# Gathers of 8 KB expert rows: pairs released by every second landing in place of each by the landing two before

## The chip, the cores and the metric

The kernel runs as one program on the 8 cores of one Trainium2 chip. Cores don't exchange data; each computes 64 of the 512 output tokens. The time is the device time of the slowest core, in microseconds (us).

## What is computed

One decoder layer on 512 tokens of width 1024: two token mixers (an RWKV-7 scan and latent attention) behind one input projection, a residual, and then the part that matters here, a layer of product-key experts. Cut to that part:

```
def peer_ffn(hn, ...):
    q = (xt @ peer_w_query)                       # 8 heads, two half queries each
    sc = einsum(q, peer_sub_keys); top 16 of each half; top 16 of their 256 sums
    expert_idx, gates                             # 8 heads x 16 picks = 128 experts per token
    u = peer_u[idx]
    act = gelu(einsum("td,ted->te", x_blk, u))    # a dot product per pick
    return einsum("te,ted->td", g * act, peer_v[idx])
out = h + peer_ffn(rms_norm(h))
```

Each token reads 128 rows of `peer_u` and 128 of `peer_v`, chosen by the data.

## The kernel before, in words

Token blocks of 64 are dealt out so that an odd core has a late block and an even core an early one. The mixers of a late block need all tokens before it, so there are two programs: "late" (odd cores, a window of T = 512 tokens) and "early" (even cores, a window of 256). Both run `phase_trunk` (the mixers) and then `phase_peer` (the experts), with the same work in `phase_peer` for either.

In `phase_peer` the 64 tokens take two groups of 64 partitions, four heads in each, so that 64 picks (`PICKS`) remain per partition. Pick j is one indirect DMA that POOL issues (L1875): 128 partitions each fetch one row of 8 KB from `peer_uv`, in which a row of `peer_u` and the same row of `peer_v` lie side by side, 1,048,576 bytes in all. Picks 62 and 63 (`WHOLE` = 62) are fetched in halves instead, by four DMAs of half that size (L1881), which come last in POOL's program.

The rows go to 19 buffers (`NROWS`) in turn. For pick j VectorE waits for the landing and forms the dot product (L1848), ScalarE applies the Gelu (L1750), VectorE makes a 128x64 weight matrix (L1841), and TensorE adds weight times row into PSUM (L1710). When that is done, `row_used` counts up and the buffer is free. After pick 63 the sums are copied out and stored.

POOL's program is a plain loop over j. Ahead of gather j it waits for the index (`picks_ready`), from j = 19 on for the buffer (`row_used`), and, in the early program alone (`paced`), for the landing of an earlier gather. Since a core's POOL runs in order, a wait ahead of gather j also holds all later ones. The wait stands ahead of the test for `WHOLE`, so it is made for j = 62 and 63 too, and what it waits for there holds the four halves:

```
for j in range(PICKS):
    ...
    if paced and j >= NROWS:
        landing, at_least = row_slot(j - IN_FLIGHT)
        pool.wait_ge(row_ld[landing], at_least)
    if j < WHOLE:
        pool.indirect_dma_start(...).then_inc(row_ld[s], 16)
```

The late program has no such wait; there a gather goes out as soon as its buffer is free.

Of the kernel before, what the change touches and what calls it, by code (L numbers as in the profile page):

```python
# [26 lines left out]
T = 512  # L27
# [1572 lines left out]
def phase_peer(nc, k, io):  # L1600
# [17 lines left out]
    early = [k.view(kb, [2 * D]) for kb in (0, 8, 56, 64, 72, 80, 98, 138, 154.25, 178.25)]  # L1618
    rows = early + [k.view(kb, [2 * D]) for kb in (106, 122, 90, 162.25, 114, 146.25, 130, 186.25, 170.25)]
    NROWS = len(rows)  # L1620
    paced, IN_FLIGHT = k.window < T, 2
    ps = k.ps
    fold = k.const("fold_twice")[:, 0:C]
    iota = k.const("iota").unsqueeze(1).unsqueeze(1)
    with nc.Block() as block:  # L1625
# [12 lines left out]
        def row_slot(j):  # L1638
            return j % NROWS, 16 * (j // NROWS + 1)
# [215 lines left out]
        @block.gpsimd  # L1855
        def _(pool):
            for j in range(PICKS):
                if j == 0:
                    pool.wait_ge(picks_ready, 1)
                if j == TOPK // 2:  # L1860
                    pool.wait_ge(picks_ready, 2)
                if j and j % TOPK == 0:
                    pool.wait_ge(picks_ready, j // TOPK + 2)
                s, _ = row_slot(j)
                if j == len(early):
                    pool.wait_ge(q_done, HL)
                if j == NROWS - 1:
                    pool.wait_ge(sc_done, HL)
                if j >= NROWS:
                    pool.wait_ge(row_used, j - NROWS + 1)  # L1870
                if paced and j >= NROWS:
                    landing, at_least = row_slot(j - IN_FLIGHT)
                    pool.wait_ge(row_ld[landing], at_least)
                if j < WHOLE:
                    pool.indirect_dma_start(rows[s], None, io["peer_uv"], bass.IndirectOffsetOnAxis(ap=index[:, j:j + 1], axis=0)).then_inc(row_ld[s], 16)  # L1875
            halves = io["peer_uv"].rearrange("n (s d) -> (n s) d", s=2)
            pool.wait_ge(split_ready, 1)
            for side in range(2):
                for n in range(SPLIT):
                    s, _ = row_slot(WHOLE + n)  # L1880
                    pool.indirect_dma_start(rows[s][:, side * D:(side + 1) * D], None, halves, bass.IndirectOffsetOnAxis(ap=split_index[:, side, n:n + 1], axis=0)).then_inc(v_ld[n] if side else row_ld[s], 16)  # L1881
# [164 lines left out]
```

## Time and profile before

| | |
|---|---|
| median of 3 runs | 473.75 us (473.32 to 474.52) |
| profiled execution, its own time | 475.55 us |
| its span on the slowest core (core 4, early) | 473.7 us |
| spans of the early cores 0, 2, 4, 6 | 472.5, 469.7, 473.7, 472.8 us |
| spans of the late cores 1, 3, 5, 7 | 462.6, 461.7, 459.4, 459.2 us |

The span runs from the first to the last instruction of a core; 1.85 us of the profiled execution lie outside core 4's. The four even cores run the early program and end last. All times below are counted from the start of the core's own span.

### The profile page before, as it was taken

How to read it: one execution, taken by the hardware profiler on the slowest of the kernel's cores; microseconds unless marked ns; L12 is line 12 of the kernel's file. 1: busy time of each engine (PE TensorE's matmuls, PEld its weight loads, DVE VectorE, ACT ScalarE, POOL GpSimd, SP SyncE). 2: the span in 40 equal slices, each digit the busy share in tenths (PEclk: the TensorE clock that was granted, in tenths of full speed). 3: DMA queues.
4: the chain of work that ended last, by engine and by line, in shares of the span. 5: the costliest groups of instructions: out<-in, count | busy, mean ns of one | idle time of the engine just before them, and what ended most of it. 6: DMA issues, size and time to landing. Idle time of an engine off the chain costs nothing.

```text
span 473.7 us, 6840 instructions; the slowest of 8 cores (459.2 to 473.7 us)
## 1 busy us (share of the span) xinstructions
PE 303.9 (64%) x2542; PEld 141.0 (30%) x2542; DVE 247.6 (52%) x644; ACT 119.8 (25%) x329; POOL 110.3 (23%) x135
## 2 busy tenths in 40 slices
PE   3486977888899986868640964544545555545454
PEld 1365755776555443334220211000000000000000
DVE  0357659775686533117999983333333333333333
ACT  0449685446754122012121110000000000000000
POOL 1281000017400000001760003333323333333330
PEclk9998788979999999979955795555555555555556
DMA  3953454236533889994999997888888999999864
GB/s 78 274 185 109 138 147 130 82 99 192 136 90 88 189 201 408 415 421 202 295 338 331 340 374 248 272 259 255 259 272 248 259 255 261 254 273 263 261 221 158
DMA packets 20840, 109.91 MB, mean 232 GB/s; under 512 B 2752, under 2 KB 4256, under 8 KB 10688
## 3 DMA queue, kind: packets, MB, share of 16 engines
q0 software_dynamic: 9504, 67.11, 46.1%
q1 hardware_dynamic: 10880, 42.09, 28.2%
q8 instruction: 23, 0.38, 0.3%
q10 hardware_dynamic: 416, 0.20, 0.2%
q14 instruction: 17, 0.14, 0.1%
HBM read 109.03 MB, written 0.26 MB: 231 GB/s over the span
## 4 chain that ended last, share of the span: by engine, by line
DMA 40%; issue 5%; PE 4%; POOL 4%; DVE 2%; another core or an unknown queue 0%; POOLq 0%; DVEq 0%
DMA arena<-in_peer_uv_dram,arena 40%; POOL arena L1875 3%; PE ps L1710 2%; PE ps L1654 1%; PE ps L1682 0%; POOLq L1625 0%; POOL arena L1881 0%; DVE arena L1775 0%; PE ps L1664 0%; DVE arena L1774 0%; DVE arena L1768 0%; DVE arena L1841 0%; DVE arena L1853 0%; PE ps L1675 0%
## 5 line engine op out<-in xcount | busy, mean ns | idle before, releaser
L1710 PE MATMUL ps<-arena 128*64 128x512 f32 x256 | 112.6, 978 | 113.4 <-DVE arena L1841 113.3
L1848 DVE CUSTOM_DVE_ANT_0 arena<-arena 128x1024 f32<-128x1024 f32 x64 | 78.4, 1225 | 117.2 <-DMA arena<-in_peer_uv_dram,arena 117.0
L1875 POOL DMA_INDIRECT arena<-in_peer_uv_dram,arena x62 | 74.4, 1200 | 253.9 <-DVE arena L1797 99.0
L1710 PEld LDWEIGHTS ps<-arena 128*64 128x64 f32 x256 | 20.4, 191 | 205.7 <-issue 205.7
L1750 ACT ACTIVATE arena<-arena 128x1 f32<-128x1 f32 x64 | 13.0, 203 | 199.1 <-DVE arena L1848 199.1
L481 PE MATMUL ps<-arena 128*128 128x65 f16 (+2 forms) x408 | 35.9, 250 | 9.0 <-DVE arena L1218 7.2
L481 PEld LDWEIGHTS ps<-arena 128*128 128x128 f16 (+1 forms) x408 | 28.6, 105 | 17.9 <-issue 10.4
L1585 POOL TENSOR_TENSOR arena<-arena,consts 128x256 f32<-128x256 f32 x20 | 14.4, 751 | 70.7 <-PE ps L530 59.8
L1218 DVE SCALAR_TENSOR_TENSOR arena<-arena 128x1024 f16<-128x1024 f32 (+1 forms) x18 | 20.7, 1149 | 12.9 <-ACT arena L975 12.8
L1841 DVE TENSOR_SCALAR arena<-consts,arena 128x64 f32<-128x64 f32 x64 | 19.9, 311 | 0.0
L975 ACT ACTIVATE arena<-arena 128x1024 f16<-128x1024 f32 (+1 forms) x18 | 17.6, 976 | 2.1 <-DMA arena<-in_w_in_dram 2.0
L1654 PE MATMUL ps<-arena 128*64 128x512 f32 x64 | 16.4, 658 | 0.0
L829 PE MATMUL ps<-arena 128*64 128x512 f32 x64 | 15.6, 602 | 1.2 <-DMA arena<-in_w_gate_dram 1.2
L622 PE MATMUL ps<-arena 64*64 64x64 f32 x576 | 13.8, 226 | 3.3 <-ACT arena L1158 2.2
L499 PE MATMUL ps<-arena 128*128 128x256 f32 x48 | 12.9, 429 | 4.4 <-DVE arena L1229 4.4
L622 PEld LDWEIGHTS ps<-arena 64*64 64x64 f32 x576 | 11.0, 134 | 11.8 <-DVE arena L1446 6.2
L1093 ACT ACTIVATE arena<-arena 64x128 f32<-64x128 f32 x40 | 12.3, 308 | 2.6 <-DVE arena L1383 1.9
L499 PEld LDWEIGHTS ps<-arena 128*128 128x128 f32 x48 | 10.1, 218 | 6.8 <-DVE arena L1229 5.4
L1446 DVE TENSOR_TENSOR arena<-ps,arena 128x256 f32<-128x256 f32 x16 | 6.7, 416 | 9.5 <-PE ps L622 9.2
L1158 ACT ACTIVATE arena<-ps 128x256 f32<-128x256 f32 x20 | 7.7, 384 | 11.7 <-PE ps L622 10.2
L925 PE MATMUL ps<-arena 128*64 128x256 f32 (+1 forms) x48 | 7.3, 454 | 4.0 <-DMA arena<-in_mla_w_o_dram 2.2
L1664 PE MATMUL ps<-consts,arena 128*128 128x64 f32 x32 | 5.3, 318 | 7.1 <-ACT arena L1735 6.2
(332 smaller groups left out, 418.8 us busy)
## 6 DMA issues: line engine op xcount, KB each, us to landing
arena<-in_w_in_dram SPq DMA_DIRECT2D x18, 512.0 KB, 4.1
arena<-in_w_gate_dram SPq DMA_DIRECT2D x16, 512.0 KB, 5.5
arena<-in_w_q_dram SPq DMA_DIRECT2D x8, 1024.0 KB, 21.6
arena<-in_w_out_dram SPq DMA_DIRECT2D x8, 512.0 KB, 16.6
arena<-in_mla_w_o_dram SPq DMA_DIRECT2D x4, 512.0 KB
arena<-in_rw_w_o_dram SPq DMA_DIRECT2D x4, 512.0 KB
arena<-in_peer_uv_dram,arena POOLq DMA_INDIRECT x66, 7.4
arena<-in_xT_dram SPq DMA_DIRECT2D x4, 256.0 KB, 8.3
```

Source lines behind the costliest of these rows:

```text
L481: last = pe.matmul(ps[0:m, bank_of(name), 0:cols.stop - cols.start], w[:, part_of(name), f, 0:m], xs[:, f, cols], start=f == 0 and w is w_ ...
L499: last = pe.matmul(whole(bank_of(TILES[n])), ring[n % NRAW][:, f], xw[:, f], start=f == 0, stop=f == KT - 1)
L622: last = pe.matmul(ps[out, bank_ + b, i * C:(i + 1) * C], stationary[rows, s_at + q], moving[rows, m_at + q], start=True, stop=True)
L829: last = pe.matmul(ps[HALF[b], 6 + side], xo[:, f], w_gate[f][:, at_:at_ + T], start=f == 0, stop=f == KT - 1)
L975: act.activation(w_hi[:, part_of(name), :, 0:tile_m(name)], tile_raw(name), ACT.Copy, scale=SCALE).then_inc(w_hi_ready, 1)
L1218: dve.scalar_tensor_tensor(w_lo[:, part_of(name), :, 0:m], tile_raw(name), SCALE, w_hi[:, part_of(name), :, 0:m], ALU.mult, ALU.subtract). ...
L1585: pool.tensor_tensor(group(dst, g), group(AabT, g), level_mask(f"level{level}_t", slice(0, P), GP), ALU.mult).then_inc(level_ready, 1)
L1654: last = pe.matmul(ps[HALF[b], 1 + l % 2], hwT[:, i, HALF[b]], k.w_q[l][b][:, i], start=i == 0, stop=i == 3)
L1710: last = pe.matmul(ps[HALF[b], 5 + b], weights[:, j % 4], rows[s][:, D + b * T:D + (b + 1) * T], start=False, stop=j == PICKS - 1)
L1841: dve.tensor_scalar(weights[:, j % 4], fold, acts[:, j:j + 1], gates[:, j:j + 1], ALU.mult, ALU.mult).then_inc(weight_ready, 1)
L1848: dve.tensor_tensor_reduce(junk, rows[s][:, 0:D], xrep, 1.0, 0.0, ALU.mult, ALU.add, dots[:, j:j + 1]).then_inc(dot_done, 1)
L1875: pool.indirect_dma_start(rows[s], None, io["peer_uv"], bass.IndirectOffsetOnAxis(ap=index[:, j:j + 1], axis=0)).then_inc(row_ld[s], 16)
```

## The change

In the early program the landing that gather j (j from 19 to 63) waits for is j - 2 for even j, as before, and j - 3 for odd j. So an odd gather waits for the same landing as the even one ahead of it:

| j | 19 | 20 | 21 | 22 | 23 | ... | 60 | 61 | 62 | 63 |
|---|---|---|---|---|---|---|---|---|---|---|
| waits for the landing of, before | 17 | 18 | 19 | 20 | 21 | ... | 58 | 59 | 60 | 61 |
| now | 16 | 18 | 18 | 20 | 20 | ... | 58 | 58 | 60 | 60 |

Instructions and their order are the same on every engine; on POOL of the early program the waits of the odd j change, and nothing in the late program.

```
-    paced, IN_FLIGHT = k.window < T, 2
+    paced = k.window < T
...
-                    landing, at_least = row_slot(j - IN_FLIGHT)
+                    landing, at_least = row_slot(j - 2 - j % 2)
                     pool.wait_ge(row_ld[landing], at_least)
```

## Rows read from the trace of the kernel before

**Rows 1.** Span and mean granted TensorE clock, slowest late and slowest early core.

```profile
core 1: 462.6 us, clock 0.857
core 4: 473.7 us, clock 0.744
```

**Rows 2.** Chain that ended last on core 4, share of the span by engine.

```profile
DMA 40%; issue 5%; PE 4%; POOL 4%; DVE 2%; another core or an unknown queue 0%; POOLq 0%; DVEq 0%
```

**Rows 3.** POOL of core 4: start, duration, instruction [idle before <-releaser], 283 to 459 us.

```profile
283.56 1.29 POOL L1875 DMA_INDIRECT arena<-in_peer_uv_dram,arena  x1 [34.00 <-PE ps L1710]
286.87 1.30 POOL L1875 DMA_INDIRECT arena<-in_peer_uv_dram,arena  x1 [2.02 <-DMA arena<-in_peer_uv_dram,arena]
...
416.11 1.30 POOL L1875 DMA_INDIRECT arena<-in_peer_uv_dram,arena  x1 [3.74 <-DMA arena<-in_peer_uv_dram,arena]
419.15 1.30 POOL L1875 DMA_INDIRECT arena<-in_peer_uv_dram,arena  x1 [1.74 <-PE ps L1710]
424.08 1.30 POOL L1875 DMA_INDIRECT arena<-in_peer_uv_dram,arena  x1 [3.64 <-DMA arena<-in_peer_uv_dram,arena]
427.29 1.30 POOL L1875 DMA_INDIRECT arena<-in_peer_uv_dram,arena  x1 [1.91 <-PE ps L1710]
432.13 1.30 POOL L1875 DMA_INDIRECT arena<-in_peer_uv_dram,arena  x1 [3.53 <-DMA arena<-in_peer_uv_dram,arena]
435.37 1.30 POOL L1875 DMA_INDIRECT arena<-in_peer_uv_dram,arena  x1 [1.94 <-PE ps L1710]
440.22 1.30 POOL L1875 DMA_INDIRECT arena<-in_peer_uv_dram,arena  x1 [3.56 <-DMA arena<-in_peer_uv_dram,arena]
444.01 1.30 POOL L1875 DMA_INDIRECT arena<-in_peer_uv_dram,arena  x1 [2.48 <-DMA arena<-in_peer_uv_dram,arena]
448.31 1.30 POOL L1875 DMA_INDIRECT arena<-in_peer_uv_dram,arena  x1 [3.01 <-DMA arena<-in_peer_uv_dram,arena]
451.45 1.30 POOL L1875 DMA_INDIRECT arena<-in_peer_uv_dram,arena  x1 [1.84 <-PE ps L1710]
458.05 1.19 POOL L1881 DMA_INDIRECT arena<-in_peer_uv_dram,arena  x1 [5.31 <-PE ps L1710]
```

**Rows 4.** Chain that ended last on core 4 near 448 us: start, us, what.

```profile
447.59 0.72 issue
448.31 5.79 DMA arena<-in_peer_uv_dram,arena
```

**Rows 5.** Dot products on VectorE of core 4: picks 18, 60 and 61.

```profile
286.13 1.23 DVE L1848 CUSTOM_DVE_ANT_0 arena<-arena 128x1024 f32<-128x1024 f32 x1 [1.85 <-DMA arena<-in_peer_uv_dram,arena]
...
454.12 1.23 DVE L1848 CUSTOM_DVE_ANT_0 arena<-arena 128x1024 f32<-128x1024 f32 x1 [1.96 <-DMA arena<-in_peer_uv_dram,arena]
...
457.20 1.22 DVE L1848 CUSTOM_DVE_ANT_0 arena<-arena 128x1024 f32<-128x1024 f32 x1 [1.62 <-DMA arena<-in_peer_uv_dram,arena]
```

**Rows 6.** POOL of core 0, its first two gathers (as rows 3).

```profile
222.12 1.18 POOL L1875 DMA_INDIRECT arena<-in_peer_uv_dram,arena  x1 [100.00 <-DVE arena L1797]
223.61 0.94 POOL L1875 DMA_INDIRECT arena<-in_peer_uv_dram,arena  x1 [0.30 <-issue]
```

**Rows 7.** Those two gathers, the source line's view of each: time to landing.

```profile
DMA to landing us min/median/max: 6.9/6.9/6.9
...
DMA to landing us min/median/max: 7.8/7.8/7.8
```

**Rows 8.** Core 0 by stretches; the last three columns are granted clock, DMA share, GB/s.

```profile
222.00:224.00 2.00, 1.78 (x12) 0.90 (x14) 1.83 (x8) 0.55 (x2) 1.57 (x2) 0.70 0.00 0
```

**Rows 9.** Core 4 by stretches, columns as in rows 8.

```profile
250.00:270.00 20.00, 9.80 (x32) 2.93 (x32) 19.30 (x52) 3.42 (x12) 0.00 (x0) 0.61 0.99 338
290.00:440.00 150.00, 73.07 (x148) 11.99 (x148) 54.59 (x112) 7.50 (x37) 47.67 (x37) 0.50 0.91 261
```

**Rows 10.** Core 1 by stretches, columns as in rows 8.

```profile
250.00:270.00 20.00, 15.30 (x70) 6.92 (x68) 3.34 (x8) 1.93 (x5) 0.00 (x0) 0.83 1.01 337
290.00:440.00 150.00, 89.53 (x240) 17.47 (x240) 102.12 (x253) 16.05 (x70) 61.17 (x56) 0.67 1.01 392
```

## The prediction, made before the changed kernel was run

> **What bounds the kernel now.** I read the spans first. Core 4, an early core, ends at 473.7 us, and the latest late core, core 1, at 462.6 [rows 1]: the early cores set the time, and the late ones have 11.1 us to spare. Then the chain of work that ended last on core 4: 40% of the span is DMA [rows 2]. Then POOL's gathers in order of time [rows 3]. The first row shown is gather 19, the first that is paced, and 451.45 is gather 61; 43 paced gathers start in 167.9 us, one in 4.00 us. The releaser is a landing, or a TensorE row where that ended at about the same time: a buffer freed for gather j held pick j - 19, long used, so I take the landing in each case. The chain names the steps of one such link [rows 4]: 0.72 us from a landing to the start of the gather that waited for it, then the gather itself up to its own landing.
>
> So gather j + 2 starts one loop after gather j, where a loop is 0.72 us plus the time from issue to landing. Even and odd gathers form two chains side by side. The even chain has its start of gather 20 at 286.87 and of gather 60 at 448.31 [rows 3]: 20 loops in 161.44 us, 8.07 us each. Two gathers of 1,048,576 bytes per 8.07 us are 260 GB/s, and the stretch from 290 to 440 us shows 261 GB/s at a DMA share of 0.91 [rows 9].
>
> Is the loop long because the rings are full, or is it mostly latency? The alternating starts between 416 and 448 us answer this [rows 3]. There the gaps are 3.04 to 5.04 us in turn, over four rounds. If a gather had to queue for 4.0 us of service behind the last one, such gaps would even out in one round. The loops that begin after a wide gap (416.11, 424.08, 432.13, 440.22) take 7.97, 8.05, 8.09 and 8.09 us, mean 8.05; those after a narrow one (419.15, 427.29, 435.37) 8.14, 8.08 and 8.64, mean 8.29. A gather that finds its predecessor 1.8 us further on gains 0.24 us. The loop is nearly a constant.
>
> **The change, part by part.**
>
> *The wait of the odd gathers.* Even gather j still waits for gather j - 2. The even chain is therefore the same chain of the same loops as before; the odd gathers stop being a chain of their own and go out behind their even partner. Nothing waits for an odd landing on POOL any more. More bytes are queued after each release, but the next release comes only at the next even landing, so the rate stays at two gathers per loop: a third gather in flight is worth only what it does to the loop.
>
> *Size of the loop.* The trace has no paired gather in the paced stage, so I bound it. With its partner right behind it, an even gather follows the last odd gather by about 8.07 - 1.49 = 6.6 us instead of 4.0 (1.49 us is the gap between two issues with no wait [rows 6]). From below: core 0's first gather went into empty rings (no byte moved from 222 to 224 us [rows 8]) with a second 1.49 us behind, and landed after 6.9 us [rows 6, 7]: a loop of 7.62. The second landed at 231.4, 2.4 us after the first at 229.0, so an odd row is in about when the next even gather's bytes begin. From above: 8.29, the mean after narrow gaps, if the partner gets in the way as much as a close predecessor. I take 7.95, between the empty rings (7.62) and the wide gaps (8.05) and nearer to the latter, which were measured beside the late cores' full streams. That is 0.12 us x 20 loops = 2.4 us less; the bounds are 9.0 less and 4.4 more.
>
> The Trainium skill (DMA: Bandwidth & Descriptors, "Anatomy of one DMA — SWDGE (gpsimd) path") fits a transfer of this kind as a fixed 2.0 us plus its bytes at 436 GB/s, an estimate of 4.4 us here. With POOL's 1.3 us and the 0.72 us the loop would be 6.4 us by that page, and the even chain 33 us shorter. The empty rings' row, 6.9 us from issue to landing, does not agree, and the row decides.
>
> *The start.* Gather 19 waits for pick 16 and starts some us earlier, but it is odd. Gather 20 waits for pick 18 in both kernels (dot product at 286.13, gather at 286.87 [rows 3, 5]), so the even chain starts where it did: nothing gained, and the cover is that landing.
>
> *The end.* Before, the four half gathers start when gather 61 has landed: its dot product starts at 457.20 and the first half at 458.05, 0.85 us later [rows 3, 5]. Now j = 63 waits for gather 60, which landed by 454.12 [rows 5]. Gather 61 goes out right behind 60, at 449.8 rather than 451.45. So the halves start at 454.12 + 0.85 = 454.97, 3.1 us earlier, and what follows them (landing, dot products, matmuls, copies, store) moves with them. Their bytes lie behind gather 61's, which lands no sooner than 2.4 us after 60, at 456.5. A first byte took at least 1.9 us from the issue [rows 6, 8], so 456.9: no loss. If 61 still lands at 457.2, 0.3 us is lost.
>
> *Engines behind.* Rows now arrive two at a time, some 2.4 us apart. VectorE needs 1.23 us for a dot product [rows 5], so both are consumed before the next pair lands; nothing is queued at POOL behind the waits but the gathers themselves.
>
> *The sum.* Core 4: 473.7 - 2.4 - 3.1 = 468.2 us. With the 1.85 us around its span 470.05, against the profiled execution's own 475.55. The median of the runs shown, 473.75, is 1.8 us below that, which I take off: **468.3 us**. The two offsets all but cancel, so spans below can be read as times.
>
> *What the late cores pay.* From 250 to 270 us, unpaced, cores 4 and 1 moved 338 and 337 GB/s, 675 in all; in the paced stage 261 and 392, 653 in all [rows 9, 10]. What one kind gains seems to be taken from the other. At a loop of 7.95 an early core moves 264 GB/s, 3 more over 159 us, 0.5 MB; a late core at 392 GB/s makes that up in 1.2 us and ends at 463.8. Not on the path.
>
> **The rivals.**
>
> *1. The loop shrinks a lot and the late cores become the bound.* For it: the early DMA share of 0.91 and 261 GB/s against 338 unpaced [rows 9] leave room, and the empty rings are a sign. At a loop of 7.62 the early core ends at 473.7 - 3.1 - 9.0 = 461.6; it moves 275 GB/s, 14 more over 152 us, 2.1 MB, 5.4 us for core 1, which ends at 468.0. The two curves cross near a loop of 7.8, at about 465.5 us: less than that can't be had while the sum of the rates holds. The point from which it is no gain is core 1 losing all its 11.1 us, 4.35 MB over about 150 us, 29 GB/s: an early rate near 291 and a loop of 7.2. Below, the kernel is slower: at 6.9 (304 GB/s for 138 us, 6.1 MB, 15.5 us) 478 us.
>
> The Trainium skill (HBM Reference, "Specifications (TRN2)") says that the two cores of a domain share its bandwidth and that each gets about 358 GB/s with both streaming. That is the ground on which speeding up the early cores could cost the late ones; the sum of 653 to 675 GB/s agrees with a shared limit, though a little below the page's 716.
>
> *2. The partner slows the even gather.* The half of the engines that are done with an even gather start on the odd one and compete with the rest. For it: 8.64 us after a narrow gap; against it: the wide-gap loops, each with a successor only 3.0 to 3.2 us behind, are the shorter ones. The end's 3.1 us is used up at a loop of 8.07 + 3.1/20 = 8.22. At 8.29 the result is 475.0; at 8.4 it is 477.2.
>
> *3. The release does nothing at all* (loop unchanged, end alone): 473.7 - 3.1 = 470.6 us. This is the edge of my forecast rather than another case.
>
> **How the numbers follow.** Below 0.3% (1.4 us) a measurement of this kernel can't be told from no change, so "same" is 472.3 to 475.2. A loop of 7.6 to 8.15, which holds the forecast and rival 3 (465.5 to 472.2): 0.60. Rival 1 with a loop of 7.25 to 7.6 (468 to 472.3): 0.12, still faster; nearer the break-even, 472.3 to 475.2: 0.07; beyond: 0.05. Rival 2 up to 475.2: 0.08; beyond: 0.08. Faster 0.72, same 0.15, slower 0.13. The range starts at the crossing, 465.5, less 0.5 for scatter, and goes to 474.0, which takes in half of the cases of no change; that leaves out 2 in 10. The forecast's own range is 465.5 to 471.5.
>
> **What would show it.** In the profile after: POOL of an early core issues in pairs 1.2 to 1.5 us apart; starts of even gathers are 7.6 to 8.15 us apart, 7.95 by my choice; the stage from 290 to 440 us moves 258 to 275 GB/s; the first half gather starts 0.9 us after the dot product of pick 60 and not of 61; early cores end at 465 to 470, late ones at 462 to 466. The forecast is wrong if the even starts are under 7.25 us apart with the late cores last, or over 8.2, or if the halves wait for something else.

## The result, and the profile after

The changed kernel takes **469.33 us** (median of 10 runs) against 473.76 for the kernel before on the same chip: ratio 0.990, 95% interval 0.987 to 0.993. Faster, 1.0 us above the forecast of 468.3. The profiled execution took 469.12 us. In some executions of any of these kernels the cores of one die show a lower granted clock and the time is some per cent longer (492.43 us in one of the ten here); ratios, and medians over the runs compared, leave these out.

Spans and granted clock by core, which answer to [rows 1]:

```profile
core 0: 465.9 us, clock 0.751
core 1: 466.9 us, clock 0.864
...
core 4: 466.7 us, clock 0.747
...
core 6: 461.2 us, clock 0.762
core 7: 464.2 us, clock 0.858
```

The early cores have come down by 6 to 12 us and the late ones have gone up by 2 to 5 (core 1 from 462.6 to 466.9). They now end together; over the runs compared, the medians of the eight cores lie between 463.1 and 465.3, and the slowest core is a late one in four of nine. The page is therefore that of core 1 now, a late core, and its chain that ended last, the answer to [rows 2], is a different chain:

```profile
DMA 26%; PE 7%; DVE 6%; POOL 2%; another core or an unknown queue 2%; issue 2%; ACT 0%; DVEq 0%
```

POOL of core 4 (start, duration, instruction, idle before), the answer to [rows 3]:

```profile
280.34 1.29 POOL L1875 DMA_INDIRECT arena<-in_peer_uv_dram,arena  x1 [33.19 <-PE ps L1710]
286.20 1.29 POOL L1875 DMA_INDIRECT arena<-in_peer_uv_dram,arena  x1 [4.57 <-DMA arena<-in_peer_uv_dram,arena]
287.79 0.94 POOL L1875 DMA_INDIRECT arena<-in_peer_uv_dram,arena  x1 [0.30 <-issue]
293.95 1.30 POOL L1875 DMA_INDIRECT arena<-in_peer_uv_dram,arena  x1 [5.22 <-DMA arena<-in_peer_uv_dram,arena]
295.56 0.93 POOL L1875 DMA_INDIRECT arena<-in_peer_uv_dram,arena  x1 [0.30 <-issue]
...
442.61 1.30 POOL L1875 DMA_INDIRECT arena<-in_peer_uv_dram,arena  x1 [5.19 <-DMA arena<-in_peer_uv_dram,arena]
444.21 0.94 POOL L1875 DMA_INDIRECT arena<-in_peer_uv_dram,arena  x1 [0.31 <-issue]
450.98 1.19 POOL L1881 DMA_INDIRECT arena<-in_peer_uv_dram,arena  x1 [5.83 <-DMA arena<-in_peer_uv_dram,arena]
```

The pairs are there, 1.60 us apart. Gather 20 starts at 286.20 and gather 60 at 442.61: 20 loops of 7.82 us, where the kernel before had 8.07. On cores 0, 2 and 6 the same two starts give 7.84 to 7.89.

Dot products of core 4, the answer to [rows 5]: picks 18, 19 and 20, and then 60 and 61.

```profile
285.46 1.22 DVE L1848 CUSTOM_DVE_ANT_0 arena<-arena 128x1024 f32<-128x1024 f32 x1 [1.70 <-DMA arena<-in_peer_uv_dram,arena]
288.20 1.22 DVE L1848 CUSTOM_DVE_ANT_0 arena<-arena 128x1024 f32<-128x1024 f32 x1 [1.28 <-DMA arena<-in_peer_uv_dram,arena]
293.21 1.23 DVE L1848 CUSTOM_DVE_ANT_0 arena<-arena 128x1024 f32<-128x1024 f32 x1 [3.56 <-DMA arena<-in_peer_uv_dram,arena]
...
450.13 1.23 DVE L1848 CUSTOM_DVE_ANT_0 arena<-arena 128x1024 f32<-128x1024 f32 x1 [3.69 <-DMA arena<-in_peer_uv_dram,arena]
453.01 1.23 DVE L1848 CUSTOM_DVE_ANT_0 arena<-arena 128x1024 f32<-128x1024 f32 x1 [1.42 <-DMA arena<-in_peer_uv_dram,arena]
```

The first half gather starts at 450.98, 0.85 us after the dot product of pick 60 and 2.0 ahead of that of 61.

The stage from 290 to 440 us, core 4 and then core 1 (the last columns are granted clock, DMA share, GB/s), against [rows 9, 10]:

```profile
290.00:440.00 150.00, 75.89 (x156) 12.42 (x154) 55.54 (x114) 7.71 (x38) 42.42 (x38) 0.50 0.85 268
```

```profile
290.00:440.00 150.00, 88.00 (x250) 18.19 (x246) 100.62 (x246) 16.59 (x70) 63.70 (x56) 0.70 1.00 387
```

Core 4 moves 7 GB/s more than before and core 1 moves 5 less. The DMA share of core 4 fell, from 0.91 to 0.85, while it moved more: a busy share is no measure of the rate here.

### The profile page after: what moved, and what is told of

Its sections match the earlier page's. It is cut to its first block and busy times, and to the rows that moved or that the text cites. A ratio compares the mean times of both kernels' runs of the same rounds, so it can differ in the third digit from the quotient of the medians.

```text
span 466.9 us, 9309 instructions; the slowest of 8 cores (461.2 to 466.9 us)
## 1 busy us (share of the span) xinstructions
PE 354.1 (76%) x3778; PEld 162.3 (35%) x3778; DVE 301.8 (65%) x664; ACT 149.8 (32%) x331; POOL 123.5 (26%) x135
## 5 line engine op out<-in xcount | busy, mean ns | idle before, releaser
L1710 PE MATMUL ps<-arena 128*64 128x512 f32 x256 | 99.2, 871 | 65.5 <-DVE arena L1841 63.2
L1875 POOL DMA_INDIRECT arena<-in_peer_uv_dram,arena x62 | 68.2, 1101 | 183.3 <-DVE arena L1797 121.2
L481 PE MATMUL ps<-arena 128*128 128x65 f16 (+2 forms) x408 | 50.1, 281 | 5.2 <-DVE arena L1218 5.2
L1585 POOL TENSOR_TENSOR arena<-arena,consts 128x512 f32<-128x512 f32 x20 | 25.8, 1326 | 92.1 <-PE ps L530 74.7
L622 PE MATMUL ps<-arena 64*64 64x64 f32 x1152 | 22.5, 222 | 7.6 <-issue 5.2
L622 PEld LDWEIGHTS ps<-arena 64*64 64x64 f32 x1152 | 19.4, 134 | 20.3 <-issue 14.6
L499 PE MATMUL ps<-arena 128*128 128x512 f32 x48 | 22.3, 610 | 1.0 <-DVE arena L1229 1.0
L1446 DVE TENSOR_TENSOR arena<-ps,arena 128x512 f32<-128x512 f32 x16 | 10.9, 682 | 14.8 <-PE ps L622 14.6
L1158 ACT ACTIVATE arena<-ps 128x512 f32<-128x512 f32 x20 | 12.0, 598 | 22.4 <-PE ps L622 19.5
L1654 PE MATMUL ps<-arena 128*64 128x512 f32 x64 | 18.1, 716 | 0.0
L1093 ACT ACTIVATE arena<-arena 64x256 f32<-64x256 f32 x40 | 16.6, 415 | 3.9 <-DVE arena L1383 3.2
L829 PE MATMUL ps<-arena 128*64 128x512 f32 x64 | 16.8, 613 | 0.0
L611 PE MATMUL ps<-arena 64*64 64x64 f32 x400 | 10.3, 240 | 2.7 <-ACT arena L1087 1.1
L602 PE MATMUL ps<-arena 64*64 64x64 f32 x256 | 9.9, 221 | 2.4 <-DVE arena L1493 2.2
```

What stands on the lines that cost most here:

```text
L481: last = pe.matmul(ps[0:m, bank_of(name), 0:cols.stop - cols.start], w[:, part_of(name), f, 0:m], xs[:, f, cols], start=f == 0 and w is w_ ...
L499: last = pe.matmul(whole(bank_of(TILES[n])), ring[n % NRAW][:, f], xw[:, f], start=f == 0, stop=f == KT - 1)
L622: last = pe.matmul(ps[out, bank_ + b, i * C:(i + 1) * C], stationary[rows, s_at + q], moving[rows, m_at + q], start=True, stop=True)
L829: last = pe.matmul(ps[HALF[b], 6 + side], xo[:, f], w_gate[f][:, at_:at_ + T], start=f == 0, stop=f == KT - 1)
L1585: pool.tensor_tensor(group(dst, g), group(AabT, g), level_mask(f"level{level}_t", slice(0, P), GP), ALU.mult).then_inc(level_ready, 1)
L1654: last = pe.matmul(ps[HALF[b], 1 + l % 2], hwT[:, i, HALF[b]], k.w_q[l][b][:, i], start=i == 0, stop=i == 3)
```

## The experiments

Theory, called *rate for rate*: how many gathers are released per loop, and by whose landing, sets the early cores' rate; the end gains by itself; and what the early cores take beyond their old rate, the late ones lose. Rival, *bursts*: it is the issuing in pairs that costs the late cores. Below, "early (late) median" is the median of the spans of the early (late) cores over all runs compared. The kernel before has early medians of 470.6 to 471.2 and late ones of 461.5 to 462.1 on the chips of these runs.

**The end alone.** Against the kernel before:

```
-landing, at_least = row_slot(j - IN_FLIGHT)
+landing, at_least = row_slot(j - 2 - (j == PICKS - 1))
```

> Only the last wait is changed against the kernel before: gather j waits for j - 2 throughout, but j = 63 waits for pick 60, so that the four halves go out after the landing of pick 60 and not of 61. My theory (rate for rate: the loop of the paced gathers is the same, and the late cores lose only what the early ones take): even and odd starts stay 8.0 us per loop, the halves start some 3 us earlier, early cores end at 467 to 471 us and late ones at 459 to 463 as before; time 470.5, ratio 0.993. The rival (bursts: it is the issuing in pairs that costs the late cores) expects the same here, since nothing is paired.

Measured: 470.82 us, ratio 0.9945 (0.9912 to 0.9979). Early median 466.6, late 461.2. POOL of core 4 at the end, gathers 60 and 61 and the first half, and the dot products of picks 60 and 61:

```profile
443.44 1.29 POOL L1875 DMA_INDIRECT arena<-in_peer_uv_dram,arena  x1 [2.35 <-DMA arena<-in_peer_uv_dram,arena]
448.13 1.29 POOL L1875 DMA_INDIRECT arena<-in_peer_uv_dram,arena  x1 [3.40 <-DMA arena<-in_peer_uv_dram,arena]
451.40 1.18 POOL L1881 DMA_INDIRECT arena<-in_peer_uv_dram,arena  x1 [1.98 <-PE ps L1710]
```

```profile
450.55 1.23 DVE L1848 CUSTOM_DVE_ANT_0 arena<-arena 128x1024 f32<-128x1024 f32 x1 [1.70 <-DMA arena<-in_peer_uv_dram,arena]
454.47 1.23 DVE L1848 CUSTOM_DVE_ANT_0 arena<-arena 128x1024 f32<-128x1024 f32 x1 [2.46 <-DMA arena<-in_peer_uv_dram,arena]
```

The halves go out 0.85 us after pick 60's landing; 61 lands 3.9 us later. The early cores gain 4.0 us, more than the 3.1 read off core 4 before: between the dot products of picks 60 and 61 the kernel before has 3.1, 3.3, 3.1 and 4.7 us on cores 0, 2, 4 and 6, and this one 3.5 to 3.9. The late cores lose nothing.

**The loop alone.** Against the changed kernel:

```
-row_slot(j - 2 - j % 2)
+row_slot(j - 2 - (j % 2 if j < WHOLE else 0))
```

> The pairs of the changed kernel, but j = 63 waits for pick 61 again, so that the halves go out after the landing of gather 61. Rate for rate: even starts 7.85 us apart as in the changed kernel, halves about 2.9 us later than there, early cores 466 to 470 us, late ones 463 to 467; time 471, ratio 0.994 to the kernel before. If the loop's gain and the end's gain add up, this ratio and that of the end alone multiply to the changed kernel's 0.990 or a little less, as the late cores hold the changed kernel up. Bursts: the same early cores, late ones 463 to 467 as well.

Measured: 472.01 us, ratio 0.9942 (0.9913 to 0.9971). Early median 467.1, late 465.6: the early cores gain 3.5 us and the late ones lose 4.0. So the whole cost to the late cores comes with the loop and none with the end. The two ratios multiply to 0.989; the changed kernel has 0.990.

**Three chains.** Against the kernel before: `IN_FLIGHT` is 3, so every gather waits for j - 3.

> Every gather of the early cores waits for j - 3: three chains side by side in place of two. Rate for rate, with the loop mostly latency: three gathers per loop, the loop grows to 9.5 to 10.5 us since the rings fill, early rate 300 to 335 GB/s, early cores end at 440 to 452 us, late cores fall to 340 to 365 GB/s and end at 474 to 480: time 476, ratio 1.00 to 1.015, slower than the changed kernel by 5 to 10 us. A rival that says the rate follows the mean number in flight, which the pairs had already raised most of the way, expects an early rate of 270 to 285, early cores at 455 to 462 and a time of 466 to 470.

Measured: 480.74 us, ratio 1.013 (1.008 to 1.017). The stage from 290 to 400 us of core 4, then of core 5:

```profile
290.00:400.00 110.00, 68.89 (x144) 11.24 (x140) 51.49 (x106) 7.10 (x35) 45.17 (x35) 0.52 0.99 336
```

```profile
290.00:400.00 110.00, 59.37 (x166) 13.19 (x163) 74.17 (x195) 12.92 (x51) 50.88 (x46) 0.63 1.00 339
```

One more chain lifts the early cores close to the 338 GB/s of the unpaced stretch [rows 9]; they end at a median of 430 us, earlier than I expected, and the late ones at 477.5. With as many as three in flight at times, the pairs move 268. So the greatest number in flight does not set the rate; the rival of this run, which had 270 to 285 GB/s, is out.

**The second gather releases.** Pairs again, but even j waits for j - 1 and odd j for j - 2:

```
-row_slot(j - 2 - j % 2)
+row_slot(j - 1 - j % 2)
```

> Pairs released by the landing of the second gather of the last pair (even j waits for j - 1, odd j for j - 2): one chain of two gathers, never more than two in flight, as in the kernel before. My theory (the loop is latency, and what counts is how many gathers go out per loop and whose landing releases them): the loop becomes 0.72 us plus the time from the even issue to the odd landing, some 10 us; early rate 200 to 215 GB/s, early cores end at 505 to 525 us, late ones at 450 to 460 with over 400 GB/s; time 505 to 525. A rival, that the rate follows the greatest number in flight, expects the time of the kernel before, 470 to 476.

Measured: 529.64 us, ratio 1.113 (1.104 to 1.123); early median 525.5, late 460.0. On core 4 the early rate is 196 GB/s, and core 5 has 394:

```profile
290.00:440.00 150.00, 55.27 (x112) 9.08 (x112) 40.92 (x84) 5.68 (x28) 31.24 (x28) 0.50 0.61 196
```

```profile
290.00:440.00 150.00, 92.37 (x252) 19.44 (x252) 102.81 (x254) 17.00 (x72) 59.16 (x56) 0.67 1.00 394
```

At most two in flight, as in the kernel before, and 54 us slower than that on the same chip (475.35): the releasing landing is what counts. Its even gathers go out with nothing of their own core's in flight and land 6.8 us later (a core's mean over the pairs that start before 440 us is 6.8 to 6.9); the odd row follows 3.1 to 3.2 us behind, and the 0.76 us from that landing to the next gather's start complete the loop of 10.7. I had expected over 400 GB/s of the late cores, but they stay at 394 to 396, against 392 to 396 in the kernel before, although the early ones left 65 GB/s. The sums below show that this is no fixed ceiling of theirs.

**Pairs held back.** Three kernels put memsets of POOL and waits for them ahead of each even gather of the changed kernel, to bring pairs back to the old rate and so part the two theories. First 128x32:

```
+if j % 2 == 0 and j < WHOLE:
+    pool.memset(k.view(55, [32]), 0.0).then_inc(held, 1)
+    pool.wait_ge(held, j // 2 - 9)
```

> The changed kernel with a small memset of POOL and a wait for it ahead of each even gather, which holds each pair back by about 0.25 us (scratch memory that nobody reads), so that pairs run at about the old rate. Rate for rate: even starts 8.05 to 8.15 us apart, early rate 258 to 262 GB/s, early cores 468 to 472, and the late cores are back at 459 to 463 us with 392 to 396 GB/s; time 470.5, ratio 0.993. Bursts: the early cores as above but the late cores stay at 463 to 467 us and 385 to 390 GB/s, although the early rate is that of before.

Measured: 470.93 us, ratio 0.992 (0.988 to 0.996), early median 464.4, late 466.2, loops 7.80 to 7.99. Next to nothing was held: from landing to gather 0.80 us pass, where the changed kernel has 0.76 (the 0.72 of [rows 4] and two steps of 0.02 ahead of it). Then `[32]` became `[256]`:

> The held pairs again with a memset eight times as wide (128x256) ahead of each even gather: the narrow one ended within the 0.7 us that pass between a landing and the gather it releases, so it held nothing. This one should add some 0.17 us to each loop: even starts 8.0 us apart, the pace of the kernel before, with the pairs and the earlier halves of the changed one. Rate for rate: early rate 260 to 263 GB/s, late cores back at a median of 461 to 462 us (392 to 400 GB/s), early cores at 466 to 468, time 470.5. Bursts: early cores the same, late cores still at 464 to 465 us and 390 GB/s.

Measured: 470.14 us, ratio 0.988 (0.983 to 0.994), early median 463.9, late 465.3, loops 7.80 to 7.91, and again 0.80 us from landing to gather: not held either. Then two such memsets, each waited for:

> The pairs held by two 128x256 memsets one after the other, each waited for, ahead of every even gather: one memset and its wait took 0.8 us from landing to gather where the plain release takes 0.72, so the second should really delay, by some 0.45 us. Even starts 8.25 to 8.4 us apart, early rate 250 to 255 GB/s, below that of the kernel before. Rate for rate: late cores at a median of 460 to 462 us and 395 to 400 GB/s; early cores at a median of 473 to 475 (464 and 20 loops of 0.45), time 478. Bursts: the late cores stay at 464 to 465 us and 390 GB/s though the early cores move less than before.

Measured: 471.61 us, ratio 0.993 (0.990 to 0.996), early median 465.8, late 466.1. This one did hold. The chain of core 4:

```profile
295.34 0.02 issue
295.37 0.02 POOLq L1874
295.38 0.07 issue
295.45 0.32 POOL arena L1877
295.77 0.05 issue
295.82 0.31 POOL arena L1877
296.13 0.04 issue
296.18 0.02 POOLq L1874
296.19 0.21 issue
296.41 6.62 DMA arena<-in_peer_uv_dram,arena
```

The gather goes out 1.07 us after the landing instead of 0.76, but it lands in 6.6 us; over all pairs in 6.8 to 6.9, where the changed kernel has 7.1 to 7.2. The loop stays at 7.84 to 7.98 and the early rate at 262 to 268 GB/s. So a delay of some 0.3 us costs nothing. The reading that fits, and that no run here tests by itself, is that in the changed kernel an even gather waits that long in the rings (the DMA engines' queues) behind the odd one of the pair before, which lands only 3.0 to 3.1 us after its partner. As the rate did not come down, these three runs leave *bursts* open.

**Free halves.** The kernel before without a wait for a landing at j = 62 and 63:

```
-if paced and j >= NROWS:
+if paced and NROWS <= j < WHOLE:
```

> The kernel before, but the waits for a landing end with j = 61, so that the four halves go out right behind gather 61 and wait for their buffers alone. Rate for rate: paced stage as before (8.0 us per loop, early 262, late 397 GB/s), halves start 5 to 6 us earlier than before, early cores 465 to 466 us (median 470.6 in the kernel before), late ones 461 to 462: time 469, ratio 0.990 to 0.993. If the last rows' landings are the limit instead, the gain stops at that of the end alone, 0.9945.

Measured: 469.78 us, ratio 0.987 (0.981 to 0.993), early median 465.0, late 461.3. The early cores gain 6.2 us without a pair in the kernel, and the late ones lose nothing. The whole gain of the changed kernel (ratio 0.990) can thus be had without its pairs; the intervals overlap, so which of the two is faster stays open.

**Pairs and free halves.** The same edit on the changed kernel:

> The changed kernel with free halves: no wait for a landing at j = 62 and 63. Rate for rate: early cores earlier by 2 to 3 us, at a median of 461 to 462; the late ones no earlier, 464 to 465, so the time is theirs: 468 to 469, ratio 0.987 to 0.990, not better than the changed kernel by more than 0.3%. If the early cores had still set the changed kernel's time, it falls with them, to 466 to 467.

Measured: 471.70 us, ratio 0.991 (0.988 to 0.995). Spans:

```profile
core 4: 459.5 us, clock 0.753
core 5: 470.2 us, clock 0.850
core 6: 459.4 us, clock 0.766
core 7: 468.1 us, clock 0.856
```

Early median 462.1, late 467.0, and a late core was the slowest in every run compared. What the early cores still gained was worth nothing.

**The changed kernel again,** on the chip of the pairs held twice, of the run just above and of the last run below:

> The changed kernel itself, beside the others on one chip: ratio 0.990 to the kernel before within its interval, early and late medians both at 464 to 465 us.

Measured: 470.86 us, ratio 0.992 (0.989 to 0.995), early median 464.6, late 465.8.

**Half the pairs, free halves.** Against the changed kernel, the free halves and

```
-row_slot(j - 2 - j % 2)
+row_slot(j - 2 - (j % 2 if j < 40 else 0))
```

> A try at a version that beats both: pairs up to gather 39, the old wait for j - 2 from 40 to 61, and free halves. Rate for rate: half of the loop's gain (1.7 us on the early cores, 2 us off the late ones) and all of the halves': early cores at 463 to 464 us, late ones at 463, so that neither kind waits for the other; time 467 to 468, ratio 0.985 to 0.988, a little under the changed kernel's 0.990. If the late cores lose by the issuing in pairs rather than by rate the result is the same within 1 us, as pairs stand in half of the stage.

Measured: 468.35 us, ratio 0.986 (0.980 to 0.991), early median 464.6, late 462.7. And once more beside the changed kernel:

> Pairs up to gather 39 and free halves once more, now beside the changed kernel: early cores at a median of 464, late ones at 462.5; time 0 to 2 us below the changed kernel's. If the difference seen between chips was chance, the two are equal within 0.3%.

Measured: 468.58 us, ratio 0.988 (0.984 to 0.991), early median 464.6, late 464.1. It has the lowest times seen, 2.3 us under the changed kernel on the same chip. It came out ahead in both series, but its intervals overlap those of the changed kernel and of the free halves alone.

**The sum of the rates.** Early and late rate from 290 to 420 us, averaged over the cores of either kind and added, in GB/s:

| | early | late | sum |
|---|---|---|---|
| before | 261.5 | 398 | 659.5 |
| end alone | 261.5 | 397.3 | 658.8 |
| free halves | 261.3 | 397.5 | 658.8 |
| changed | 268.5 | 390.8 | 659.3 |
| loop alone | 267.8 | 390.3 | 658.0 |
| changed, again | 267.5 | 388.5 | 656.0 |
| pairs, free halves | 267.3 | 387.5 | 654.8 |
| second gather releases | 196.3 | 395.3 | 591.5 |

In the four kernels with pairs at 267 to 269 GB/s, the early cores gain 6 to 7 GB/s and the late ones lose 7 to 11; the sum is lower by 0 to 5. How much is rate for rate depends on the stretch. The late cores issue their last gathers between 404 and 414 us, so the window above takes in the tail of their stream. From 300 to 360 us, with that stream full, the averages are:

| | early | late | sum |
|---|---|---|---|
| before | 263.3 | 407.3 | 670.5 |
| end alone | 262.3 | 405.8 | 668.0 |
| free halves | 265.8 | 405.0 | 670.8 |
| changed | 267.0 | 393.0 | 660.0 |
| changed, again | 267.3 | 390.8 | 658.0 |
| second gather releases | 202.8 | 399.5 | 602.3 |

Here the late cores lose 12 to 17 GB/s where the early ones gain 1 to 5; the other kernels with pairs at this pace have late rates of 388 to 393 too. And beside pairs at 203 GB/s they move less than beside unpaired gathers at 262 to 266, where rate for rate would give them at least as much. The half pairs show the same within one execution. From 300 to 360 us, paired, their late cores have 393 and 392 GB/s (first and second run); from 370 to 400 us, no longer paired, 405 and 398, while the early rate falls from 270 to 263. In the kernel before the late rate falls between these two stretches, from 407 to 393.

So rate for rate alone does not account for these rates, and the traces point to a cost of the pairs themselves, as *bursts* has it. It is not shown by a run of its own: these are single profiled executions, no run holds pairs at the old rate, and with the second gather releasing the late cores still ended no later than before (460.0 against 462.1). How large that cost is, and how a pair comes to slow a neighbour, stays open.

## Why the prediction was right, and where it missed

*Two gathers per loop, whatever is in flight*: right, and shown. The second gather releasing (two in flight, 196 GB/s) and three chains (336) have it from both sides; the changed kernel's 268 is two gathers in 7.82 us.

*The loop*: 7.95 us forecast, 7.82 to 7.89 measured, inside the bounds of 7.62 and 8.29. On core 4 the term is 5.0 us in place of 2.4; the early median by the loop alone gained 3.5. The empty rings would have been the better guide: 6.9 us in the rows, 6.8 with the second gather releasing, and the changed kernel's even gathers land in 7.1. The step "an odd row is in about when the next even gather's bytes begin" was off: I had 2.4 us between the landings of a pair from core 0's first two gathers, and 3.0 to 3.1 is what the stage shows, which fits the 0.3 us in the rings. That the loop is "nearly a constant" was too plain: it gave back what the held pairs added.

*The start*: right, gather 20 still waits for pick 18 (285.46, then 286.20); that it starts 0.7 us earlier than before was not forecast. *The end*: the halves start 0.85 us after pick 60's landing, as forecast; its size, forecast as 3.1 us, is 2.9 on core 4 (61 lands at 453.01, 60 at 450.13) and 4.0 over the early cores by the end alone. One term was left out: loops were counted from start to start, up to gather 60's start, and its own flight was taken as before, 5.8 us to its dot product, the shortest of the four early cores. With its partner behind it, it took 7.5 on core 4, 1.7 more. The first half starts 7.1 us earlier (450.98 for 458.05): 0.7 from the start, 5.0 from the loops and 3.1 from the end, less 1.7.

*The late cores*: "Not on the path" failed. I priced them at 1.2 us and 463.8; core 1 ended at 466.9, and the late median rose by some 4 us (461.5 to 465.8 on one chip). Part follows from the loop, if rate for rate holds: at 7.85 instead of 7.95 the rate is 7 GB/s up instead of 3, 1.1 MB over some 157 us, 2.8 us of a late core. The rest, some 1.5 us, has no term in the forecast; the rates from 300 to 360 us point to the pairs themselves. So rival 1's outcome, late cores level with the early ones, arrived where the text had put the crossing, at a loop of 7.8, but only in part by its mechanism; the medians of either kind are now 464 to 466 us.

*The sum*: core 4 came out 1.5 us better than forecast (466.7 for 468.2), core 1 3.1 worse, and the time 1.0 us above. That it came so close is in part luck: the loop gained more than forecast, gather 60's flight took some of that back, and the late cores' loss was too small in the forecast. With eight cores at one level instead of four, the slowest lies higher above the rest: its median is 467.4 with core medians of 463.1 to 465.3, some 3 us apart, where the kernel before, on other chips, has 473 with early medians of 471, some 2 apart. The forecast took one execution's slowest core and had no term for that.

*Rival 2*, the partner slowing the even gather, did not happen: over the stage it lands in 7.1 us with its partner 1.6 us behind, and before took 7.3.

The Trainium skill's sharing rule (HBM Reference, "Specifications (TRN2)") bore out in kind: from 290 to 420 us the sum stayed at 655 to 660 GB/s while the shares moved, in all kernels of the first table but the last, whose late cores left unused what the early ones gave up. With three chains the shares are about equal, 336 and 339 on cores 4 and 5, 675 in all, and below the page's 358 for each.

## What to carry to other kernels

Where transfers wait for earlier landings, draw the chain of waits and count transfers per loop of the releasing chain; the greatest number in flight tells little. When two kinds of core share one bandwidth and one kind is to be sped up, write down both end times as functions of the rate and look for the crossing: past it the other kind sets the time, and at it all cores stand level and their scatter counts. Check on the traces whether the sum of the rates holds, and in which stretch: here the slower kind's gain explained only part of the other's loss. Look at the end of a paced stage by itself: a wait that only paces is often still made by the last transfers, where releasing it cost nobody anything here.

## What was not expected of the hardware

A 128x256 memset of 0.31 us and a wait for it, put between a landing and the gather it releases, lengthened the 0.76 us there to only 0.80. From 290 to 440 us a late core's gathers move 394 to 396 GB/s at a DMA share of 1.00 to 1.01 beside early cores at 196 GB/s, no more than beside early cores at 261; from 300 to 360 us it is 400 and 407. And an early core's DMA share fell from 0.91 to 0.85 as its rate rose from 261 to 268 GB/s.
